# Score heads in pairs, query projections of 258 columns, and attention loops written out

## What was changed

Columns 0 to 13 of the recurrence queries and of the attention queries are no longer projected; GpSimd sets them to zero once in `z_q`. The score heads are issued two at a time ahead of every second unit, the two halves of the partitions in turn. The score loop becomes two loops of two passes. The attention loops of TensorE and VectorE become straight code; ScalarE's stays a loop.

```diff
+            pool.wait_ge(x_turned, KT)
+            pool.memset(z_q[:, :, 0:T0], 0.0).then_inc(q_edge, 1)
...
-                for n in range(3):
-                    pool.tensor_copy(qkv_st[:, n, :], z_att[:, ds(h + 8 * n, 1), :].rearrange("p a t -> p (a t)"))\
+                for n, t0 in enumerate((T0, 0, 0)):
+                    pool.tensor_copy(qkv_st[:, n, t0:T], z_att[:, ds(h + 8 * n, 1), t0:T].rearrange("p a t -> p (a t)"))\
...
-            with pe.Fori(0, 4) as i:
+            def query_forget(i, t0):
                 for u in range(4):
-                    pe.wait_ge(iq_staged, 2 * i + (u // 2 + 1))
-                    pe.wait_ge(relu_done, 8 * i + (2 * u + 2))
-                    half = slice(64 * (u % 2), 64 * (u % 2) + 64)
-                    for t in range(2):
-                        ins = mm(ps[2 + 2 * (u % 2) + t][:, 0:T], iq_st[u // 2][half, P * t:P * t + P], ki[half, :],
-                                 start=True, stop=True)
-                    ins.then_inc(scored, 1)
+                    if u % 2 == 0:
+                        pe.wait_ge(iq_staged, 2 * i + (u // 2 + 1))
+                        pe.wait_ge(relu_done, 8 * i + (2 * u + 4))
+                        for t in range(2):
+                            for b in range(2):
+                                half = slice(64 * b, 64 * b + 64)
+                                ins = mm(ps[2 + 2 * b + t][:, 0:T], iq_st[u // 2][half, P * t:P * t + P], ki[half, :],
+                                         start=True, stop=True)
+                                if t == 1:
+                                    ins.then_inc(scored, 1)
                     n = U_QFI + u
                     pe.wait_ge(z_free, 4 * i + (n + 1))
-                    project(4 * i + n, n % 4, n % 2, 0)
+                    project(4 * i + n, n % 4, n % 2, t0)
+            with pe.Fori(0, 2) as i:
+                query_forget(i, T0)
+            with pe.Fori(2, 4) as i:
+                query_forget(i, 0)
...
-            with pe.Fori(0, 2) as i:
+            for i in range(2):
                 for u in range(12):
...
-                    project(12 * i + n, n % 4, n % 2, 0, tuple(zip(cuts, cuts[1:])), jobs)
+                    project(12 * i + n, n % 4, n % 2, T0 if 12 * i + u < 8 else 0, tuple(zip(cuts, cuts[1:])), jobs)
...
+                    act.wait_ge(q_edge, 1)
                     activation(z_q[:], z_q[:], ACT.Silu).then_inc(sig_ready, 1)
...
-            with dve.Fori(0, 4) as i:
+            def add_score(i, t0):
...
+                    v.tensor_copy(z_qf[:, ds(4 * i + u, 1), t0:T].rearrange("p a t -> p (a t)"),
+                                  ps[m % 2][:, 0:T - t0]).then_inc(z_free, 1)
+
+            with dve.Fori(0, 2) as i:
+                add_score(i, T0)
+            with dve.Fori(2, 4) as i:
+                add_score(i, 0)
...
-            with dve.Fori(0, 2) as i:
-                steps.enter(i, 16)
+            for i in range(2):
                 for u in range(12):
...
+                    t0 = T0 if 12 * i + u < 8 else 0
+                    v.tensor_copy(z_att[:, 12 * i + u, t0:T], ps[m % 2][:, 0:T - t0]).then_inc(z_free, 1)
```

More of the change, by code:

```diff
@@ L260, in hybrid_block @@
         bias_ready = sem("bias_ready")
+        q_edge = sem("q_edge")
         sig_ready = sem("sig_ready")
@@ L1306, in _ @@
                     dve.wait_ge(projected, 4 * i + (m + 1))
-                    v.tensor_copy(z_qf[:, ds(4 * i + u, 1), :].rearrange("p a t -> p (a t)"), ps[m % 2][:, 0:T])\
-                        .then_inc(z_free, 1)
+                    v.tensor_copy(z_qf[:, ds(4 * i + u, 1), t0:T].rearrange("p a t -> p (a t)"),
[4 more added lines that the diff above has]
+                add_score(i, 0)
             def top_keys(t, rounds):
@@ L1415, in _ @@
                     dve.wait_ge(projected, 12 * i + (m + 1))
-                    v.tensor_copy(z_att[:, ds(12 * i + u, 1), :].rearrange("p a t -> p (a t)"), ps[m % 2][:, 0:T])\
-                        .then_inc(z_free, 1)
+                    t0 = T0 if 12 * i + u < 8 else 0
+                    v.tensor_copy(z_att[:, 12 * i + u, t0:T], ps[m % 2][:, 0:T - t0]).then_inc(z_free, 1)
                     if u % 3 == 2:
                         advance(16 * i + k + 1, 8 * i + (k + 1) // 2, 4 * ((k + 1) % 2))
-            steps.leave(2)
             advance(32, 16, 0, False)
```

## What the kernel has to compute

```python
# 16 meta tokens are put ahead of 256 tokens: T = 272 positions; the 16 are dropped at the end
u = rmsnorm(h, attn_norm_w)
z = u @ w_in                                   # all projections at once
hq, hf, hi, hg, aq, ak, av, iq, ik, iw, ga, gb = split_cols(z, IN_SIZES)
y_h = hgrn2_mix(hq, hf, hi, hg, lbs, hgrn_norm_w)          # recurrence; hq is its query
y_a = dsa_mix(aq, ak, av, iq, rmsnorm(ik, w), iw, topk)    # sparse attention; aq is its query
#   inside: s_idx = einsum('bqhd,bsd->bqhs', qi, ki)       # 16 score heads of 64 channels
#           score = einsum('bqh,bqhs->bqs', wi, relu(s_idx))
m = sigmoid(ga) * (y_h @ w_branch_hgrn) + sigmoid(gb) * (y_a @ w_branch_dsa)
h = h + m @ w_out
u = rmsnorm(h, ffn_norm_w)
a = causal_dwconv(u @ w_ffn_gate, ...)         # reaches two positions back
h = h + (silu(a) * (u @ w_ffn_up)) @ w_ffn_down
return rmsnorm(h, final_norm_w)[:, 16:]
```

## Baseline

| what | us |
|---|---|
| median of 3 runs | 1751.43 |
| lowest and highest run | 1748.84, 1752.01 |
| profiled execution: its own time | 1753.83 |
| profiled execution: span in the trace | 1752.2 |
| TensorE matmul busy in the span | 1711.5 (98%) |
| VectorE busy | 1063.4 (61%) |
| ScalarE busy | 740.1 (42%) |
| GpSimd busy | 90.4 (5%) |

### One profiled run, no edit

The page is one execution under the profiler, slowest core; times in us unless marked ns, Lnnn a source line. Parts: engine busy times, 40 slices in busy tenths (PEclk is TensorE's granted clock), DMA queues, the critical chain, the costliest instruction groups (busy, mean ns, idle before and its releaser), DMA issues.

```text
span 1752.2 us, 32506 instructions
## 1 busy us (share of the span) xinstructions
PE 1711.5 (98%) x12835; PEld 1610.0 (92%) x12835; DVE 1063.4 (61%) x1441; ACT 740.1 (42%) x798; POOL 90.4 (5%) x186
## 2 busy tenths in 40 slices
PE   6999999999999999999999999999999999999998
PEld 5989998889889999789999999999988999999886
DVE  4454597766755555677655566666544666666453
ACT  6333354444422232456544444554433344344342
POOL 0000010000010011110123200000000000000000
PEclk9999999999999999999999999999999999999999
DMA  6654455545543434135765555565455555555652
GB/s 198 172 157 141 135 167 186 162 156 167 162 143 108 146 97 131 63 114 172 237 215 172 187 178 174 186 192 192 165 195 180 185 188 192 189 176 171 217 194 84
DMA packets 249281, 291.04 MB, mean 166 GB/s; under 512 B 9745, under 2 KB 235506, under 8 KB 248818
## 3 DMA queue, kind: packets, MB, share of 16 engines
q1 hardware_dynamic: 242434, 279.45, 49.2%
q0 software_dynamic: 2176, 6.46, 1.1%
q10 hardware_dynamic: 4608, 4.23, 0.7%
HBM read 283.66 MB, written 6.32 MB: 166 GB/s over the span
## 4 chain that ended last, share of the span: by engine, by line
PE 91%; DVE 4%; issue 2%; ACT 1%; DMA 1%; SPq 0%; ACTq 0%; DVEq 0%
PE ps L597 24%; PE ps L598 22%; PE ps L599 22%; PE ps L909 5%; PE ps L908 5%; PE ps L906 5%; PE ps L722 2%; PE ps L700 2%; PE ps L674 1%; PE ps L727 1%; DVE w_lo L1228 1%; ACT w_hi L950 1%; DMA raw<-in_w_in_dram 1%; PE ps L640 0%; DVE score L1313 0%
## 5 line engine op out<-in xcount | busy, mean ns | idle before, releaser
L597 PE MATMUL ps<-u_hi,w_hi 128*128 128x258 f32 (+2 forms) x2976 | 863.1, 290 | 6.6 <-DVE z_v L1340 2.5
L599 PE MATMUL ps<-u_hi,w_lo 128*128 128x258 f32 (+2 forms) x2976 | 848.3, 285 | 0.0
L598 PE MATMUL ps<-u_lo,w_hi 128*128 128x258 f32 (+2 forms) x2976 | 848.3, 285 | 0.0
L1228 DVE TENSOR_TENSOR w_lo<-raw,w_hi 128x2048 fp32r<-128x2048 f32 x262 | 602.8, 2301 | 303.1 <-ACT w_hi L950 303.0
L950 ACT ACTIVATE w_hi<-raw 128x2048 fp32r<-128x2048 f32 x262 | 501.5, 1914 | 514.6 <-PE ps L599 328.3
L597 PEld LDWEIGHTS ps<-u_hi,w_hi 128*128 128x128 f32 x2976 | 565.3, 190 | 25.0 <-issue 14.9
L598 PEld LDWEIGHTS ps<-u_lo,w_hi 128*128 128x128 f32 x2976 | 565.9, 190 | 0.1
L599 PEld LDWEIGHTS ps<-u_hi,w_lo 128*128 128x128 f32 x2976 | 565.4, 190 | 0.0
L906 PE MATMUL ps<-w_hi,hid_hi 128*128 128x512 f32 x352 | 137.8, 391 | 0.0
L909 PE MATMUL ps<-w_lo,hid_hi 128*128 128x512 f32 x352 | 137.1, 389 | 0.0
L908 PE MATMUL ps<-w_hi,hid_lo 128*128 128x512 f32 x352 | 137.0, 389 | 0.0
(11 more groups left out here) (245 smaller groups left out, 1526.8 us busy)
## 6 DMA issues: line engine op xcount, KB each, us to landing
raw<-in_w_in_dram SPq DMA_DIRECT2D x48, 2048.0 KB, 8.5
raw<-in_w_ffn_gate_dram SPq DMA_DIRECT2D x22, 2048.0 KB, 8.0
raw<-in_w_ffn_up_dram SPq DMA_DIRECT2D x22, 2048.0 KB, 8.0
raw<-in_w_ffn_down_dram SPq DMA_DIRECT2D x20, 2048.0 KB, 7.7
raw<-in_w_out_dram SPq DMA_DIRECT2D x8, 2048.0 KB, 8.9
raw<-in_w_branch_hgrn_dram SPq DMA_DIRECT2D x8, 1024.0 KB, 5.5
raw<-in_w_branch_dsa_dram SPq DMA_DIRECT2D x8, 1024.0 KB, 8.4
gate_spill<-gate_st ACTq DMA_DIRECT2D x32, 129.0 KB, 1.8
```

What stands on the lines that cost most here:

```text
L597: mm(acc, w_hi[s][:, k, :], mov_hi(k), start=(k == first), stop=False)
L598: mm(acc, w_hi[s][:, k, :], mov_lo(k), start=False, stop=False)
L599: ins = mm(acc, w_lo[s][:, k, :], mov_hi(k), start=False, stop=(k == last))
L1228: v.tensor_tensor(w_lo[m % 4][:], raw[(m // 2) % 2][:, :, P * (m % 2):P * (m % 2) + P], w_hi[m % 4][:].bitcast(F32), ALU.subtract).then_in ...
```

## Expected

TensorE was taken to bound the kernel where the change acts. Columns 5.1, score heads 8.5 and loop edge 4.5 us sum to 18.1 us; less about half a microsecond given back, that makes 1734 us, range 1729 to 1740.

## On the chip

The edit saved 1.3% of the run time.

The median went from 1751.72 us (4 runs, 1748.84 to 1754.43) to 1728.72 us (4 runs, 1726.16 to 1730.89): ratio 0.9871, 95% interval 0.9853 to 0.9888.

The account below looks back on a forecast made before the run.

Parts of the forecast that it names:

- What bounds: Score and attention units: TensorE's matmuls follow without gaps and other engines wait, so cuts in its stream come off the end.
- Columns: Sixteen query units, 48 matmuls each, go from 272 to 258 columns: 768 x 0.0067 us, 5.1 us saved.
- Give-back: First recurrence steps already wait on other engines; shorter attention units should give back about half a microsecond.
- Loop edge: TensorE's twelve-unit attention loop: written out, the 2.15 us gap and low clock after it go, about 4.5 us saved.
- Score pairs: Score heads on different array halves: a pair takes about 1.3 us instead of 2.36; eight pairs save about 8.5 us.
- rival without overlap: Score heads: if the array halves do not overlap, some 5 us are missing and the time is 1739 us.
- The other side: Longer straight code starves instruction supply; four stalls, 19 us, eat the gain: 1752 us; chances same 0.03, slower 0.02.

## Looking back

### Why the prediction came out as it did

The main cause of the 23.0 us is the issue of score heads in pairs. Put alone into the kernel before, it took the time from 1751.4 to 1739.5 us, 11.9 us; in its trace each of the eight pairs of units is 1.29 us shorter, 10.3 us. TensorE's written-out attention loop (4.9 us alone) and the 258 columns (5.1 us lost when they are put back) come behind it. VectorE's written-out loop alone gave 0.0 us. These sum to 21.9 us; the remaining 1.1 us is within what four runs of a kernel scatter (4.7 us between the lowest and the highest after).

The traces, counted from the first score head, which leaves out the differing start of the two executions, are 24.2 us apart: 10.3 us pairs, 4.8 us loop edge, 4.6 us columns, 3.3 us at the start of the attention units, and about 1 us in small differences.

**What bounds.** The prediction held that TensorE's matmuls follow one another without gaps in both stages, so that each cut in its stream arrives at the end. Mostly they do: TensorE is busy for 98% of the span before and after, and all that comes behind the attention units takes 537.6 us in both traces. At the start of the attention units they did not; that is the term left out below.

**Columns.** Forecast 5.1 us, from 0.119 and 0.126 us per product; putting 272 columns back cost 5.1 us in the times, and in the traces 2.6 us in the score stage and 2.0 us in the attention units. Right in mechanism and size.

**Give-back.** The prediction took off half a microsecond, because the first recurrence steps already wait on other engines. The traces bear it out. Put back to 272 columns, TensorE waited 1.64 us for GpSimd ahead of the first step; with 258 columns it waits 1.87 us there and another 0.22 us, which no engine explains, ahead of the second:

```profile
487.64 0.43 PE L729 MATMUL ps<-a_st,kv_tok 128*128 128x64 f32 x2 [1.64 <-POOL a_st L521]
```

```profile
481.13 0.43 PE L729 MATMUL ps<-a_st,kv_tok 128*128 128x64 f32 x2 [1.87 <-POOL a_st L521]
...
489.65 0.41 PE L729 MATMUL ps<-a_st,kv_tok 128*128 128x64 f32 x2 [0.22 <-issue]
```

That is 0.45 us more idle time, and of the 2.6 us of the columns 2.0 us arrived in the first sixteen state updates (the products that close a step of the recurrence; 97.9 us with 272 columns, 95.9 us with 258). The times are too coarse to show half a microsecond.

**Loop edge.** Forecast 4.5 us: a gap of 2.15 us at the back edge of the twelve-unit loop and a stretch at half clock behind it. With TensorE's loop alone written out, the steps on either side of the edge came from 11.20 to 6.41 us, and the time fell by 4.9 us. Right. In the trace of before a 16 KB transfer of instructions ran from 600.3 to 601.4 us, and the gap from 600.8 to 603.0 us. The trace agrees with what the Trainium skill, Runtime: NRT & Kernel Launch, section "Instruction fetch mechanics", states: instructions are fetched ahead in sequence, and a taken branch to a target outside the held window has to wait for a fetch. The gap was 2.15 us in the loop of twelve units, and none appears at the edges of the four-unit score loop, whose heads stay 7.355 us apart throughout. That the gap is such a fetch is argued; that it goes with TensorE's loop is measured.

**Score pairs: the mis-sized term.** Forecast 8.5 us, from a pair of about 1.3 us instead of twice 1.18 us, because the two passes of one product were thought to hold up the product behind them. Measured: 10.3 us in the trace. Two things were sized wrongly. The halves overlap fully: a pair took 1.19 us, a single head's time, in either order of its products. And an insertion between units costs beyond its passes: with both heads of a pair on one half, so that nothing can overlap, a pair took 2.09 us and the kernel 1735.6 us, 6.9 us above the change; overlap is worth about 7 us, and eight insertions fewer about 3 us more. The prediction's rival without overlap, "some 5 us" missing, did not follow from its own sum, whose whole term of 8.5 us rests on overlap. The Trainium skill, TensorEngine Tiling (Array Packing), section "Key Properties", states that different tiles can load weights and multiply in parallel; 1.19 against 2.09 us agrees with it.

**The start of the attention units: the term left out.** The sum has nothing for it, yet in the traces the first sixteen state updates became 5.3 us shorter (101.2 to 95.9 us), of which the columns explain 2.0 us. In the window view (columns: stretch, its length, busy PE, PEld, DVE, ACT, POOL, granted clock, DMA share, GB/s) the start of the stage before

```profile
498.00:503.00 5.00, 5.00 (x33) 4.85 (x34) 1.89 (x7) 0.00 (x0) 0.65 (x3) 0.66 1.09 364
503.00:508.00 5.00, 3.48 (x28) 3.26 (x27) 0.56 (x2) 2.18 (x2) 0.00 (x0) 1.00 1.10 349
508.00:513.00 5.00, 4.81 (x32) 4.67 (x33) 3.77 (x7) 0.00 (x0) 1.46 (x4) 0.68 0.25 81
```

and after

```profile
481.00:486.00 5.00, 4.87 (x36) 4.73 (x37) 2.13 (x7) 0.00 (x0) 1.02 (x5) 0.78 1.09 362
486.00:491.00 5.00, 4.78 (x39) 4.58 (x41) 1.69 (x1) 2.18 (x2) 0.00 (x0) 0.88 1.10 350
491.00:496.00 5.00, 5.00 (x48) 4.88 (x49) 2.72 (x8) 1.33 (x2) 1.46 (x4) 1.00 0.34 107
```

differ in one idle time of TensorE (1.5 of the middle 5 us before) and in the low clock that followed it (0.68). That idle time stands in front of the second step before, and in the kernel after only the 0.22 us shown above are left of it:

```profile
508.19 0.43 PE L719 MATMUL ps<-a_st,kv_tok 128*128 128x64 f32 x2 [1.71 <-ACT kv_tok L1084]
```

It ended when ScalarE had split the first weights of the stage and copied the tokens (`kv_tok`) behind that. The weights landed 10.2 us after their issue before and 8.4 us after. Of the 3.3 us, 1.8 us lie in the first interval between updates, which holds the wait, and 1.5 us in the second, which before ran in part at the low clock.

The eight traces fall into two groups. With pairs, both loops written out and the score loop in two copies together (the kernel after and the runs that changed the order of a pair, its half or the columns) the weights landed after 8.4 to 8.6 us, and the sixteen updates took 97.9 us even at 272 columns. TensorE's loop alone gave 9.9 us and 101.0 us, VectorE's alone 9.7 us and 100.7 us, pairs alone 9.9 us and 99.1 us (there TensorE ran the first interval at a granted clock of 0.68 and was still busy when the weights came). The DMA rows show what goes with it. In the kernel before and these three runs, fifteen of the sixteen parts of the transfer had landed when the last still took 1.3 to 1.6 us more, and a 16 KB transfer of instructions (1.15 us) had begun 1.4 to 1.7 us ahead of the first part's landing. In the other four it began 4.7 to 5.2 us behind the landing of the last part, and all parts landed within 0.6 us. That the instructions held up the last part is argued from these times, and which part of the combination moves their transfer was not tested. The times leave the effect about 1 us, the traces 3.3 us.

**The other side.** The longer straight code was to starve the supply of instructions, 1752 us. It did not: the longest idle time of TensorE in the attention units after that no engine explains is 0.2 us.

**The number.** Forecast 1734 us with a range of 1729 to 1740 us; measured 1728.72 us, just below it. The terms summed to 17.6 us. Of the 5.4 us missing from 23.0 us, the traces put 1.8 us in the pairs, 3.3 us in the start of the attention units and 0.3 us in the loop edge. That this fits so closely is partly luck, as each median moves by a microsecond or two with its few runs. One trace of each kernel alone would mislead: 3.6 us of the 27.8 us between the two lie ahead of the first changed matmul, where the granted clock rose at 26 us in one and at 35 us in the other.

### What to carry to other kernels

Small-contraction products that sit on different halves of the array ran side by side here (eight passes in 1.19 us instead of 2.09 us), so put them next to each other rather than one by one between long products; when the array is the limit, the number of such insertions counts as well as their length. Look at the back edge of a long TensorE loop: a gap "issue" there, with low clock behind it, was worth more than its own length (4.8 us for a gap of 2.15 us), and writing out that engine's loop alone was enough. A pace read from start to start (0.119 against 0.126 us) times the number of products is a forecast to trust where the engine has no gaps; where it waits, as at the start of the attention units, look first at what ends the wait, as that can move for a reason outside the sum.

### What the runs showed of the hardware that was not expected

Two score heads on the two halves take the time of one, 1.19 us, even when both products of the lower half are issued ahead of those of the upper: the passes still start two by two, 14 ns apart. Four passes on one half take 0.79 us from the first start to the last, so if the upper half had begun only with the last of them, a pair would have taken about 2 us, an estimate (0.79 us and the 1.18 us of a single head). Each half seems to take its products in its own order; the records do not name the half, so that reading is argued, while the 1.20 us in this order and the 2.09 us on one half are measured.

A transfer of instructions as small as 16 KB goes with a late landing of 2 MB of weights: in the four traces where it began ahead of the landing, the last sixteenth came 1.3 to 1.6 us behind the others; in the four where it began later, all came within 0.6 us.
